# Loads of the FFN's weight tiles issued from two engines instead of one

## The chip, the cores and the metric

The kernel runs on the 8 cores of one Trainium2 chip. Each core has TensorE (PE in the profile), VectorE (DVE), ScalarE (ACT), GpSimd (POOL) and SyncE (SP), and 16 DMA engines. Every core computes 64 of the 512 rows of the sequence and reads all weights; nothing is exchanged between cores. The time is device microseconds of the slowest core, the median of the runs.

## The reference

One encoder layer in float32, sequence 512, width 2048. The part that the change touches is the last one:

```
h = h + concat(deltanet, window_attention) @ w_out        # 2048 x 2048
h = h + memory_cross_attention(rmsnorm(h), rmsnorm(mem))
f = rmsnorm(h)
h = h + (silu(f @ w_gate) * (f @ w_up)) @ w_down          # 2048 x 5632, twice, and 5632 x 2048
out = rmsnorm(h)
```

The three matrices of the FFN are 138 MB of weights, and each core reads all of them.

## The kernel before

Weights come in tiles of 128 partitions by 1024 floats (512 KB), numbered in the order in which TensorE uses them. The FFN's tiles are 168 to 431. `ffn_events` (line 315) writes that order out for all engines. The hidden width of 5632 is cut into 11 blocks. A block has 8 gate tiles (`g`), 8 up tiles (`up`) and, one block behind, 8 down tiles (`dn`). Among them stand `ge` and `ue` (the block's gate and up sums leave PSUM, on ScalarE and VectorE), and `ft` (TensorE transposes both into another PSUM bank, ScalarE applies silu into `gT`, VectorE multiplies into `hid`). `ft` of a block stands after the second gate tile of the next block; its down tiles stand after the next block's up tiles. In the last block the order is `g` 400 to 407, `up` 408 to 415, `dn` of block 9 with `ft` of block 10 after its second tile (417), and `dn` of block 10, 424 to 431. The residual and the norm ahead of the FFN (`residual_events(1)`) lie beside the last tiles of the memory's output projection and the first gate tiles.

A tile is used whole by `pass_halves` (line 557 is its matmul): two matmuls of 64 rows by 512 columns. The profile shows four rows of 128x512 for each tile. They bump the semaphore `mm_done` once per tile.

The tiles live in a ring of 35 slots during the FFN (`RING`, built by `ring_plan`): tile n takes the slot of tile n - 35. Every tile is loaded by `w_load` (line 496), which waits in this order, on the engine that issues:

```
sp.wait_ge(S("mm_done"), last + 1)            # TensorE is through the slot's last tile
if n >= N_IN: sp.wait_ge(*landed(n - N_IN))   # tile n - 16 has landed
sp.dma_start(raw_tile(n), src)                # line 512 in the profile
```

All loads are issued by SyncE in the order of tiles, in `sync_all`. ScalarE's program for the FFN is the loop over `ffn_events()` at the end of `scalar_post`: the residual's square and norm, `ge` (line 1586, writes `gsb`) and the silu (line 1591, writes `gT`). ScalarE, like each engine, works through its list in order and stands at a wait until it is met.

Of the kernel before, what the change touches and what calls it, by code (L numbers as in the profile page):

```python
# [104 lines left out]
N_FFN = N_OM + 2 * MH  # L105
# [7 lines left out]
def ring_plan():  # L113

    plan, free, slots = [], deque((slot, -1) for slot in range(R_RAW)), R_RAW
    for n in range(N_END):
        for slot in range(GROWTH.get(n, 0)):
            free.insert(slot, (slots + slot, -1))
        slots += GROWTH.get(n, 0)
        plan.append(free.popleft())  # L120
        free.append((plan[-1][0], n))
    return plan


RING = ring_plan()
SLOTS_MORE = sum(GROWTH.values())


# [178 lines left out]
def beside(tiles, groups):  # L307

    out = []
    for n in range(max(len(tiles), len(groups))):  # L310
        out += tiles[n:n + 1] + (groups[n] if n < len(groups) else [])
    return out


def ffn_events():


    ahead, behind = residual_events(1)
    out = [("om", e) for e in range(MH)] + beside([("om", MH + e) for e in range(MH)], ahead)
    for j in range(FF_BLOCKS):  # L320
        for e in range(8):
            out.append(("g", 8 * j + e))
            if j == 0:
                out += behind[e] if e < len(behind) else []
            elif e == 1:
                out.append(("ft", j - 1))
        for e in range(8):
            out.append(("up", 8 * j + e))
            if e == 0:
                out.append(("ge", j))  # L330
        out.append(("ue", j))
        if j:
            for e in range(8):
                out.append(("dn", 8 * (j - 1) + e))
                if j == FF_BLOCKS - 1 and e == 1:
                    out.append(("ft", j))
    down = [("dn", 8 * (FF_BLOCKS - 1) + e) for e in range(8)]
    ahead, behind = residual_events(2)
    return out + down[:4] + beside(down[4:], ahead) + behind


def ffn_tile(kind, e):

    j, r = divmod(e, 8)
    if kind == "dn":
        return N_FFN + (24 * (j + 1) + 8 if j < FF_BLOCKS - 1 else 24 * FF_BLOCKS - 8) + r
    return N_FFN + (24 * j - 8 if j else 0) + (8 if kind == "up" else 0) + r


def build(nc, a, out):  # L350
# [137 lines left out]
    def raw_tile(n):  # L488
        slot = RING[n][0]
        return w_raw[:, slot, 0:wide(n)] if slot < R_RAW else w_more[slot - R_RAW][:, 0:wide(n)]  # L490

    def landed(n):

        return S(f"w_in{n % N_IN}"), 16 * (n // N_IN + 1)

    def w_load(sp, n, src):
        _, last = RING[n]
        if last >= N_OUT:
            sp.wait_ge(S("mm_done"), last + 1)
        elif last >= 0:  # L500
            sp.wait_ge(S("lo_done"), last + 1)
        elif n == N_MKV + R_RAW:
            sp.wait_ge(S("mm_done"), N_MKV)
        elif n == N_OUT + 7:
            sp.wait_ge(*once("y_tr"))
        elif n == N_OUT + 22:
            sp.wait_ge(*once("sy_tr"))
        elif n == N_OUT + 27:
            sp.wait_ge(S("mm_done"), N_OUT)
        if n >= N_IN:  # L510
            sp.wait_ge(*landed(n - N_IN))
        sp.dma_start(raw_tile(n), src).then_inc(landed(n)[0], 16)

    class Ahead:

# [734 lines left out]
    def scalar_residual(act, kind, e, st):  # L1250
        r, b = divmod(e, 2)
        if kind == "sq":
            if e == 4:
                nc.scalar.preload_act_table_set(LN_EXP)
            act.wait_ge(S("h_add"), e + 1)
            if r:
                act.wait_ge(S("h_ss"), r)
            act.activation(junk[:, b, :], Q["h"][:, b, :], ACT.Square, accum_out=st[:, b:b + 1]).then_inc(S("h_sq"), 1)
        elif kind == "rs":
            act.wait_ge(S("h_ss"), e + 1)  # L1260
            after(act_own, act, act.activation(st[:, 5:6], ps[(5, 2, 3)[e]][:, 0:1], ACT.Ln, bias=eps[:, 0:1], scale=1.0 / D))
            act.activation(st[:, 6:7], st[:, 5:6], ACT.Exp, scale=-0.5).then_inc(S("h_rs"), 1)
        elif kind == "out" and b == 0:
            act.wait_ge(S("h_rs"), 3)
            act.wait_ge(S("fin"), 1)
            act.activation(fin[:, 0, :], fin[:, 0, :], ACT.Copy, scale=st[:, 6:7]).then_inc(S("out_done0"), 1)
# [222 lines left out]
    def scalar_post(act, ahead, st):  # L1489
# [88 lines left out]
        for kind, e in ffn_events():  # L1578
            if kind in RESIDUAL:
                scalar_residual(act, kind, e, st)  # L1580
            elif kind == "ge":
                act.wait_ge(S("mm_done"), ffn_tile("g", 8 * e + 7) + 1)
                if e:
                    act.wait_ge(S("ft"), e)
                act.wait_ge(S("h_rs"), 2)
                act.activation(FB["gsb"][:, :], ps[4 + 2 * e % 3][:, :], ACT.Copy, scale=st[:, 6:7]).then_inc(S("ge"), 1)
            elif kind == "ft":
                act.wait_ge(S("ft"), e + 1)
                if e:
                    act.wait_ge(S("ff_hid"), e)  # L1590
                act.activation(FB["gT"][:, :, :].rearrange("p c t -> p (c t)"), ps[7][:, 0:4 * OWN], ACT.Silu).then_inc(S("ff_silu"), 1)  # L1591
# [116 lines left out]
    def sync_all(sp):  # L1708
        sp.dma_start(prm[:, :], a["prm"]).then_inc(S("prm_in"), 16)
        sp.dma_start(wg[:, :, :], a["wg"]).then_inc(S("wg_in"), 16)  # L1710
        sp.dma_start(xo_raw[:, :, :], a["xs"][:, :, WIN - EDGE:WIN + OWN + EDGE]).then_inc(S("xo_in"), 16)
        for q in range(4):
            w_load(sp, q, a["w_dn"][q])
            sp.dma_start(x_raw[:, 4 * q:4 * q + 4, :], a["xd"][:, 4 * q:4 * q + 4, :]).then_inc(S(f"x_in{q}"), 16)
        sp.dma_start(cst[:, :], a["cst"]).then_inc(S("cst_in"), 16)

        def plain(n0, count, name):
            for n in range(count):
                w_load(sp, n0 + n, a[name][n])

        for n in range(4, N_Z + 4):
            w_load(sp, n, a["w_dn"][n] if n < N_Z else a["w_z"][n - N_Z])
        sp.wait_ge(S("mm_done"), N_Z)
        for n in range(4, KD):
            w_load(sp, N_Z + n, a["w_z"][n])
            if n in (7, 11):
                q = n // 4 - 1
                sp.dma_start(XS["xs_raw"][:, 8 * q:8 * q + 8, :], a["xs"][:, 8 * q:8 * q + 8, :]).then_inc(S(f"x_in{q}"), 16)
        plain(N_Q, KD, "w_q")
        sp.wait_ge(S("kn"), H)  # L1730
        sp.dma_start(bias[:, :, :], a["bias"]).then_inc(S("bias_in"), 16)
        sp.dma_start(wmask[:, :], a["wmask"]).then_inc(S("bias_in"), 16)
        for n in range(4):
            w_load(sp, N_SKV + n, a["w_skv"][n])
        sp.wait_ge(S("xs_lo"), KD)
        for q in range(2):
            sp.dma_start(MM["mem_raw"][:, 8 * q:8 * q + 8, :], a["mem"][:, 8 * q:8 * q + 8, :]).then_inc(S(f"x_in{q}"), 16)
        for n in range(4, KD // 2):
            w_load(sp, N_SKV + n, a["w_skv"][n])
        plain(N_MKV, KD, "w_mkv")  # L1740
        for n in range(2 * KD):
            if n == 10:
                sp.wait_ge(*once("y_tr"))
                for half, rows in enumerate(half_rows):
                    sp.dma_start(Q["h"][rows, :, :], by_quarters(a["xo"])[half]).then_inc(S("h_in"), 16)
            w_load(sp, N_OUT + n, a["w_out"][n])
        plain(N_QM, KD // 2, "w_qm")
        plain(N_OM, 2 * MH, "w_om")
        for kind, e in ffn_events():
            if (kind, e) == ("dn", 0):  # L1750
                sp.wait_ge(*once("mo"))
                for half, rows in enumerate(half_rows):
                    sp.dma_start(gfin[rows, :, :], by_quarters(a["gfin"])[half]).then_inc(S("gfin_in"), 16)
            if kind in ("g", "up", "dn"):
                w_load(sp, ffn_tile(kind, e), a[{"g": "w_g", "up": "w_up", "dn": "w_down"}[kind]][e])
        for b in range(2):
            sp.wait_ge(S(f"out_done{b}"), 1)
            for half, rows in enumerate(half_rows):
                c0 = (2 * b + half) * 512
                sp.dma_start(out[:, c0:c0 + 512], fin[rows, b, :]).then_inc(S("out_dma"), 16)  # L1760
        sp.wait_ge(S("out_dma"), 4 * 16)
# [109 lines left out]
```

## Time and profile before

| | |
|---|---|
| median of 3 runs | 1105.71 us (1104.77 to 1126.45) |
| the profiled execution | 1112.08 us, of which the slowest core's span is 1110.3 us |
| spans of the 8 cores in it | 1096.6 to 1110.3 us |
| mean granted TensorE clock of the cores | 0.920 to 0.972 |
| TensorE busy | 944.5 us, 85% |
| VectorE, ScalarE, GpSimd busy | 409.7, 299.5, 127.8 us |
| queue of SyncE's loads | 231.51 MB, 64.7% of 16 engines' span |

The page is of core 6, the slowest. Busy times are shares of the whole span and mix stages that are bound by different things; the 40 slices and the stretches tell the stages apart. A load's row shows SyncE's issuing instruction; its time to landing is a view of its own.

### The profile page before, as it was taken

How to read it: one execution, taken by the hardware profiler on the slowest of the kernel's cores; microseconds unless marked ns; L12 is line 12 of the kernel's file. 1: busy time of each engine (PE TensorE's matmuls, PEld its weight loads, DVE VectorE, ACT ScalarE, POOL GpSimd, SP SyncE). 2: the span in 40 equal slices, each digit the busy share in tenths (PEclk: the TensorE clock that was granted, in tenths of full speed). 3: DMA queues.
4: the chain of work that ended last, by engine and by line, in shares of the span. 5: the costliest groups of instructions: out<-in, count | busy, mean ns of one | idle time of the engine just before them, and what ended most of it. 6: DMA issues, size and time to landing. Idle time of an engine off the chain costs nothing.

```text
span 1110.3 us, 15816 instructions; the slowest of 8 cores (1096.6 to 1110.3 us)
## 1 busy us (share of the span) xinstructions
PE 944.5 (85%) x6356; PEld 573.5 (52%) x6356; DVE 409.7 (37%) x804; ACT 299.5 (27%) x543; POOL 127.8 (12%) x224
## 2 busy tenths in 40 slices
PE   3999899989999997988989998999877777677675
PEld 2787787777777775657977734333211112121121
DVE  5864555555574747785465401000000000000001
ACT  5552425252524344665144402100000000000001
POOL 5521101121111110202080000000000000000000
PEclk9888788999999998898999986788799999999999
DMA  8521111221212207786273999999999999999996
GB/s 262 183 67 58 57 58 58 58 87 44 71 58 73 71 22 233 222 260 207 77 228 97 310 321 329 344 328 326 339 321 346 326 323 338 326 342 330 326 342 212
DMA packets 67112, 232.51 MB, mean 209 GB/s; under 512 B 9312, under 2 KB 9568, under 8 KB 66016
## 3 DMA queue, kind: packets, MB, share of 16 engines
q1 hardware_dynamic: 67040, 231.51, 64.7%
q8 instruction: 50, 0.82, 0.3%
q14 instruction: 22, 0.18, 0.1%
HBM read 230.95 MB, written 0.52 MB: 208 GB/s over the span
## 4 chain that ended last, share of the span: by engine, by line
PE 48%; DMA 30%; DVE 9%; ACT 8%; issue 3%; SPq 1%; ACTq 0%
DMA w_more<-w_down 12%; PE ps L557 10%; DMA w_more<-w_up 6%; PE ps L565 6%; PE ps L627 6%; DMA w_more<-w_g 5%; PE ps L568 5%; PE ps L566 5%; DMA w_raw<-w_up 3%; DVE w_lo L536 2%; ACT w_hi L530 2%; DMA w_raw<-w_down 2%; PE ps L735 1%; DVE kT L1025 1%; PE ps L729 1%
## 5 line engine op out<-in xcount | busy, mean ns | idle before, releaser
L557 PE MATMUL ps<-w_more,n 128*64 128x512 f32 x592 | 160.1, 651 | 38.7 <-DMA w_more<-w_up 22.6
L536 DVE TENSOR_TENSOR w_lo<-w_raw,w_hi 128x768 fp32r<-128x768 f32 (+1 forms) x113 | 126.8, 1122 | 105.8 <-ACT w_hi L530 105.5
L565 PE MATMUL ps<-xhl,w_hi 128*128 128x512 f32 x256 | 123.3, 482 | 17.5 <-DVE w_lo L536 17.3
L530 ACT ACTIVATE w_hi<-w_raw 128x768 fp32r<-128x768 f32 (+1 forms) x113 | 105.0, 933 | 84.2 <-PE ps L592 57.0
L557 PEld LDWEIGHTS ps<-w_more,n 128*64 128x64 f32 x592 | 36.8, 143 | 152.9 <-DMA w_more<-w_up 62.1
L557 PE MATMUL ps<-w_more,hid 128*64 128x512 f32 x304 | 83.3, 636 | 34.2 <-DMA w_more<-w_down 33.8
L566 PE MATMUL ps<-xhl,w_hi 128*128 128x512 f32 x256 | 106.4, 416 | 0.0
L568 PE MATMUL ps<-xhl,w_lo 128*128 128x512 f32 x256 | 106.3, 415 | 0.0
L1681 DVE TENSOR_SCALAR usb<-ps,st 128x512 f32<-128x512 f32 x11 | 8.3, 751 | 196.3 <-PE ps L557 196.3
L1591 ACT ACTIVATE gT<-ps 128x256 f32<-128x256 f32 x11 | 4.2, 384 | 282.3 <-PE ps L1475 282.3
L565 PEld LDWEIGHTS ps<-xhl,w_hi 128*128 128x128 f32 x256 | 52.0, 203 | 34.0 <-issue 22.5
L557 PEld LDWEIGHTS ps<-w_more,hid 128*64 128x64 f32 x304 | 16.4, 138 | 99.6 <-DMA w_more<-w_down 80.8
L1686 DVE TENSOR_TENSOR hid<-gT,ps 128x256 f32<-128x256 f32 x11 | 4.6, 422 | 162.6 <-ACT gT L1591 162.6
L568 PEld LDWEIGHTS ps<-xhl,w_lo 128*128 128x128 f32 x256 | 52.2, 204 | 11.7
L566 PEld LDWEIGHTS ps<-xhl,w_hi 128*128 128x128 f32 x256 | 52.7, 206 | 4.3
L557 PE MATMUL ps<-w_raw,n 128*64 128x512 f32 x144 | 39.5, 649 | 8.6 <-DMA w_raw<-w_up 5.6
L883 ACT ACTIVATE nb<-ps,beta 64x128 f32<-64x128 f32 x56 | 20.3, 363 | 90.9 <-PE ps L729 90.5
L729 PE MATMUL ps<-zb,Z 64*64 64x128 f32 x128 | 27.9, 300 | 17.0 <-DVE zb L1065 9.0
L546 PE MATMUL ps<-w_hi,xq 128*128 128x512 f32 x64 | 32.9, 513 | 1.5 <-DVE w_lo L536 1.4
L627 PE MATMUL ps<-T,A 64*64 64x64 f32 x720 | 32.4, 228 | 0.9 <-DVE T L1054 0.9
L592 PE MATMUL ps<-xq,w_lo 128*128 128x68 f32 x128 | 32.7, 256 | 0.0
L735 PE MATMUL ps<-nb,kd 128*128 128x128 f32 x112 | 25.8, 314 | 7.6 <-ACT nb L883 7.6
(330 smaller groups left out, 1554.2 us busy)
## 6 DMA issues: line engine op xcount, KB each, us to landing
w_more<-w_down SPq DMA_DIRECT2D x76, 512.0 KB, 18.7
w_more<-w_up SPq DMA_DIRECT2D x73, 512.0 KB, 18.9
w_more<-w_g SPq DMA_DIRECT2D x70, 512.0 KB, 19.3
w_raw<-w_dn SPq DMA_DIRECT2D x64, 384.0 KB, 3.2
w_more<-w_out SPq DMA_DIRECT2D x26, 512.0 KB, 10.8
w_raw<-w_g SPq DMA_DIRECT2D x18, 512.0 KB, 19.0
w_raw<-w_z SPq DMA_DIRECT2D x16, 512.0 KB, 4.8
w_raw<-w_q SPq DMA_DIRECT2D x16, 512.0 KB, 4.6
```

Of the source, the lines that this page charges most:

```text
L530: act.activation(w_hi[:, n % R_W, 0:wide(n)], raw_tile(n), ACT.Copy).then_inc(S("hi_done"), 1)
L536: dve.tensor_tensor(w_lo[:, n % R_W, 0:wide(n)], raw_tile(n), w_hi[:, n % R_W, 0:wide(n)].bitcast(F32), ALU.subtract).then_inc(S("lo_done" ...
L546: pe.matmul(ps[bank][:, :], x_own, parts[0][:, c0:c0 + 512], start=start, stop=False)
L557: ins = pe.matmul(ps[bank][half_rows[half], :], x_half, w[:, half * 512:(half + 1) * 512], start=start, stop=stop)
L565: pe.matmul(o, wh, h_, start=start and clears, stop=False, skip_group_check=skip)
L566: pe.matmul(o, wh, l_, start=False, stop=False, skip_group_check=skip)
L568: ins = pe.matmul(o, wl, h_, start=False, stop=stop, skip_group_check=skip)
L592: ins = pe.matmul(ps[2][:, 0:BW], parts[1][:, 0:DH], xq[:, k, 0:BW], start=False, stop=sp_, skip_group_check=True)
L627: return eight(bank, lambda o, c, half, rows: pe.matmul(o, left[rows, c, :], right[rows, c, :], start=True, stop=True))
L729: pe.matmul(ps[7][rows, P:2 * P], Z_of(hp)[rows, e // 2, :], B["zb"][rows, e % 2, :], start=True, stop=True)\
L735: pe.matmul(ps[7][:, 2 * P:3 * P], B["kd"][:, hp, e // 2, :], B["nb"][:, e % 2, :], start=True, stop=True)\
L883: act.activation(dst, ps[7][rows, P:2 * P], ACT.Copy, scale=B["beta"][rows, e // 2, h:h + 1]).then_inc(S("new"), 1)
```

## The change

ScalarE issues 115 of the 264 FFN loads: the odd tiles from 203 on, whose slot was last held by an FFN tile. `NEXT_IN` maps an FFN tile to the odd tile that takes its slot next, 35 later. In ScalarE's loop, at the place of a tile in that map, stands the load of its successor, with the same two waits. SyncE skips these tiles and issues the rest in the order as before.

```
 RING = ring_plan()
+NEXT_IN = {last: n for n, (_, last) in enumerate(RING) if last >= N_FFN and n % 2}
+BY_ACT = set(NEXT_IN.values())
...
+    def ffn_load(engine, n):
+        at = {ffn_tile(kind, e): (kind, e) for kind, e in ffn_events() if kind in ("g", "up", "dn")}
+        kind, e = at[n]
+        w_load(engine, n, a[{"g": "w_g", "up": "w_up", "dn": "w_down"}[kind]][e])
...
             if kind in RESIDUAL:
                 scalar_residual(act, kind, e, st)
+            elif kind in ("g", "up", "dn"):
+                if ffn_tile(kind, e) in NEXT_IN:
+                    ffn_load(act, NEXT_IN[ffn_tile(kind, e)])
             elif kind == "ge":
...
-            if kind in ("g", "up", "dn"):
-                w_load(sp, ffn_tile(kind, e), a[{"g": "w_g", "up": "w_up", "dn": "w_down"}[kind]][e])
+            if kind in ("g", "up", "dn") and ffn_tile(kind, e) not in BY_ACT:
+                ffn_load(sp, ffn_tile(kind, e))
```

ScalarE's list at the start of the FFN, before. L1258 is the residual's square, L1261 and L1262 make the norm's factor, L1586 is `ge`, L1591 the silu:

```order
L1258 ACTIVATE junk,st<-h 128x512 x2
L1261 ACTIVATE st<-ps,eps 128x1
L1262 ACTIVATE st<-st 128x1
L1586 ACTIVATE gsb<-ps,st 128x512
L1591 ACT_TABLE_LOAD
L1591 ACTIVATE gT<-ps 128x256
```

The same place after the change (the file is some lines longer: the square is L1265, the norm's factor L1268 and L1269, `ge` L1596, a load L514):

```order
L1265 ACTIVATE junk,st<-h 128x512
L514 DMA w_more_163<-w_down 128x1024
L514 DMA w_more_165<-w_down 128x1024
L1265 ACTIVATE junk,st<-h 128x512
L514 DMA w_more_155<-w_down 128x1024
L1268 ACTIVATE st<-ps,eps 128x1
L1269 ACTIVATE st<-st 128x1
L514 DMA w_raw<-w_g 128x1024 x2
L1596 ACTIVATE gsb<-ps,st 128x512
L514 DMA w_more_167<-w_g 128x1024
L514 DMA w_more_169<-w_g 128x1024
L514 DMA w_more_171<-w_up 128x1024
```

The two squares are now parted by two loads, and the first `ge` stands behind five loads in all, the first silu behind nine.

SyncE's list where it first skips tiles (203, 205, ...), before:

```order
L1753 DMA gfin_147<-gfin 64x2x512 x2
L512 DMA w_more10_160<-w_down 128x1024
L512 DMA w_more11_161<-w_down 128x1024
L512 DMA w_more12_162<-w_down 128x1024
L512 DMA w_more13_163<-w_down 128x1024
L512 DMA w_more14_164<-w_down 128x1024
L512 DMA w_more15_165<-w_down 128x1024
L512 DMA w_more4_154<-w_down 128x1024
L512 DMA w_more5_155<-w_down 128x1024
L512 DMA w_more6_156<-w_g 128x1024
```

and after:

```order
L1763 DMA gfin_147<-gfin 64x2x512 x2
L514 DMA w_more10_160<-w_down 128x1024
L514 DMA w_more11_161<-w_down 128x1024
L514 DMA w_more12_162<-w_down 128x1024
L514 DMA w_more14_164<-w_down 128x1024
L514 DMA w_more4_154<-w_down 128x1024
L514 DMA w_more6_156<-w_g 128x1024
```

The number at the end of a name is the buffer's. The loads into 163 and 165 (tiles 203 and 205) and into 155 (tile 207) are gone from SyncE's list; what stays keeps its order.

## Rows read from the trace of the kernel before

**Rows 1.** The page, parts 1 and 2 (40 slices of 27.8 us).

```profile
PE 944.5 (85%) x6356; PEld 573.5 (52%) x6356; DVE 409.7 (37%) x804; ACT 299.5 (27%) x543; POOL 127.8 (12%) x224
...
PEclk9888788999999998898999986788799999999999
DMA  8521111221212207786273999999999999999996
GB/s 262 183 67 58 57 58 58 58 87 44 71 58 73 71 22 233 222 260 207 77 228 97 310 321 329 344 328 326 339 321 346 326 323 338 326 342 330 326 342 212
```

**Rows 2.** Stretches; busy us and count by engine, clock, DMA share, GB/s.

```profile
700.00:780.00 80.00, 77.03 (x304) 25.81 (x302) 5.86 (x9) 6.03 (x12) 0.00 (x0) 0.81 1.00 331
780.00:1080.00 300.00, 220.85 (x890) 55.94 (x891) 9.38 (x16) 8.57 (x16) 0.00 (x0) 0.98 1.00 333
```

**Rows 3.** The same stretch on core 1.

```profile
780.00:1080.00 300.00, 220.52 (x894) 54.98 (x890) 9.38 (x16) 9.86 (x17) 0.00 (x0) 0.98 1.00 333
```

**Rows 4.** Short stretches near the end, same columns.

```profile
1040.00:1050.00 10.00, 5.88 (x24) 1.19 (x24) 0.00 (x0) 0.00 (x0) 0.00 (x0) 1.00 1.00 294
...
1070.00:1080.00 10.00, 7.71 (x30) 1.64 (x31) 0.75 (x1) 0.00 (x0) 0.00 (x0) 1.00 1.00 346
```

**Rows 5.** Line L512, 780:1080; issue ns min/median/max, who waited.

```profile
L512 SPq DMA_DIRECT2D w_more<-w_down x62: 381/1197/4310, 793.4 to 1079.8; - x62
...
  PEld ps L557: 203.0, 157
  PE ps L557: 80.8, 152
...
DMA to landing us min/median/max: 17.2/19.0/21.7
```

**Rows 6.** Line L512, 560:606.

```profile
L512 SPq DMA_DIRECT2D w_more<-w_out x4: 327/328/328, 586.1 to 600.4; - x4
...
DMA to landing us min/median/max: 3.5/7.1/13.2
```

**Rows 7.** Chain of waits, 840:1110.3; start, us, what.

```profile
1060.99 17.69 DMA w_more<-w_down
...
1080.31 20.58 DMA w_more<-w_down
1100.88 0.04 issue
1100.92 1.10 PE ps L557 x4
```

**Rows 8.** Timeline of SyncE, 640:700; start, us, instruction.

```profile
664.13 9.40 SPq L512 DMA_DIRECT2D w_more<-w_g  x6
```

**Rows 9.** Timeline, 700:735, all engines.

```profile
706.16 3.33 PE L557 MATMUL ps<-w_more,n 128*64 128x512 f32 x12
...
707.11 0.63 ACT L1258 ACTIVATE junk<-h 128x512 f32<-128x512 f32 x1 [4.32 <-DVE h L1277]
...
713.41 0.69 PE L1247 MATMUL ps<-st,cst 128*128 128x1 f32 x4
...
716.41 0.69 ACT L1586 ACTIVATE gsb<-ps,st 128x512 f32<-128x512 f32 x1 [1.77 <-PE ps L557]
...
717.24 9.63 PE L557 MATMUL ps<-w_more,n 128*64 128x512 f32 x36
```

**Rows 10.** Timeline, 744:752.

```profile
743.84 8.58 PE L557 MATMUL ps<-w_more,hid 128*64 128x512 f32 x32
```

**Rows 11.** Timeline, 800:830.

```profile
828.59 1.94 PE L557 MATMUL ps<-w_more,n 128*64 128x512 f32 x8
```

**Rows 12.** Timeline, 1078:1110.3.

```profile
1078.73 1.08 PE L557 MATMUL ps<-w_more,hid 128*64 128x512 f32 x4 [0.25 <-DMA w_more<-w_down]
...
1081.66 1.08 PE L557 MATMUL ps<-w_more,hid 128*64 128x512 f32 x4
```

## The prediction, made before the changed kernel ran

> **What bounds the kernel now.** Read the page's 40 slices first [rows 1]. From slice 24 on the DMA line reads 9 in every slice but the last and the kernel moves 310 to 346 GB/s, while TensorE falls from 9 to 6 or 7 tenths. The FFN is the part bound by its weights, although the busy share of TensorE over the whole span (85%) suggests otherwise. The stretches say it sharply: from 780 to 1080 us the 16 DMA engines are busy for a share of 1.00 at 333 GB/s, and TensorE for 220.85 of 300 us [rows 2]. Core 1 shows the same rate [rows 3]. One tile of 512 KB (524,288 bytes) at 333 GB/s takes 1.574 us; this is the beat of the FFN.
>
> Next, is the issuing the bottleneck? SyncE's load takes 1197 ns at the median and up to 4310 ns in the FFN [rows 5], 328 ns where the queue is nearly empty [rows 6]. So SyncE is busy throughout, but with being held: 19.0 us from issue to landing [rows 5] over 1.574 is 12 tiles outstanding. When twelve tiles wait in front of a load, issuing it sooner does not land it sooner. The readers stand at the landing (203.0 us of weight loads and 80.8 us of matmuls waited for these loads [rows 5]), and the chain ends with a DMA that lands at 1100.88, one tile of matmuls of 1.10 us, and the residual, norm and store up to 1110.3 [rows 7].
>
> **The change, part by part.**
> 1. *Issue.* 115 loads (odd tiles 203 to 431) go from SyncE to ScalarE; 149 FFN loads stay. 115 times 0.33 to 1.2 us [rows 5, 6] is 38 to 138 us of SyncE's sequencer freed and of ScalarE's used. Bytes and tiles are the same. Gain: nothing, because the 12 tiles outstanding cover it; without that cover it would be worth at most the excess of an issue over the beat, and 1.2 us is under 1.574.
>
> 2. *Rate.* From tile 203 two queues feed the same 16 engines: 229 tiles times 1.574 = 360 us. No stretch before has two load queues, so I bound it by the best and worst ten microseconds near the end, 346 and 294 GB/s [rows 4]: 13.5 us faster, 48 us slower. I take 333, which both cores hold over 300 us [rows 2, 3]: a difference of 0. The Trainium skill (DMA: Bandwidth & Descriptors, Issuing engines are not separate DMA queues) says that loads of several issuers interleave on the same 16 engines and that spreading them saves only issue time; that agrees with the share of 1.00 and speaks against any gain. The same page (Bandwidth) puts the HBM limit at about 358 GB/s for a core, an estimate of at most 25 us for the 360 us.
>
> 3. *Order of landing.* This is the term I expect to see. ScalarE loads tile n when TensorE is through n - 35 and n - 16 has landed. Tile 168 was issued at 664.13 [rows 8], so it lands about 19.0 us later and tile 187, 19 beats on, at 713; TensorE is through tile 168 at about 707 [rows 9]. At 713 ScalarE issues 203 into an empty queue, while SyncE has 12 tiles (188 to 199) outstanding and 200 to 202 to come, before its first skipped tile. If the engines serve both queues evenly, ScalarE gets one tile (203, 205, ...) for each second landing of these 15: seven odd tiles, 203 to 215, are in when SyncE's queue comes to 204. From there each queue has its own window of eight, so the lead of seven tiles stays: an odd tile lands some 7 x 2 x 1.574 = 22 us ahead of its even neighbour. DMA stays full; slots do (16 outstanding and 7 landed early is 23 of 35).
> At the end the odd queue is empty first, and the last seven even tiles (418 to 430) land alone, one per 1.574 us, each opening two tiles for TensorE. Two tiles back to back cost 1.94 against 1.08 for one [rows 11, 12], so 0.86 each at a granted clock near 1. Three terms: 7 x (1.72 - 1.574) = 1.0 us; the partner of the last tile, 0.9 us; and the transposes after tile 417, which put 2.93 us between the starts of 417 and 418 [rows 12], so 2.1 us over a tile, now without spare beats to make it up. Sum 4.0 us. At the slower pace of 700 to 780 (8.58 us for eight tiles [rows 10], 1.05 each, clock 0.81 [rows 2]) it is 7 x 0.53 + 1.05 + 2.5 = 7 us. With no lead it is 0. I take 4, the clock being 1.00 in the last rows [rows 4].
>
> 4. *ScalarE's other work behind its loads.* It issues in order. The square of the second half of h (707.11) now stands behind loads 203 and 205, which wait for the landing of 187 and 189, so it runs at about 717; TensorE's sum that needs it ran at 713.41, and stalls for 4 to 5 us. The first gate eviction (716.41) stands behind 207, 209 and 211, so behind the landing of 195. From the landing of 189 that is six more tiles of SyncE's queue and three of ScalarE's, 14 us, so about 731, against a need after tile 185, at 726.9 [rows 9]. Two stalls of some 5 us. They are hidden: TensorE is then computing tiles that landed some 20 us before, and gains 1.574 - 1.05 = 0.5 us on each. If that backlog were gone, they would cost about 10 us. In later blocks the lead helps: the load ahead of an eviction waits for an odd tile that came 22 us early. SyncE's gfin loads and its stores keep their places.
>
> Sum: 0 + 0 + 4.0 + 0 = +4.0 us. The profiled execution of 1112.08 would become 1116; it lies 6.4 us over the median of the runs shown, so the forecast is 1105.7 + 4 = **1110 us**.
>
> **The rivals.**
> A. *No lead, the same rate* (0.22). The queues are served in the order of issue, or the second queue changes nothing: 1106 us. The share of 1.00 speaks for it; nothing speaks against it but that two queues with work must be arbitrated somehow. It is also how it looks if the edit only moves the issue. The Trainium skill (DMA: Bandwidth & Descriptors, Queues, rings and completion order) has each engine go round its queues packet by packet, which favours the lead; no row here shows two load queues.
> B. *Two queues move more* (0.15). More requests at once fill gaps in reading. At 346 GB/s: 1105.7 - 13.5 + 4 = 1096 us; over 2% needs a gain of 26 us in 360, so 359 GB/s, which no slice reaches.
> C. *Two queues move less* (0.12), as two distant tiles are read by turns. Over 2% from 18 us in 360 (with the 4), below 317 GB/s; at 294, 1105.7 + 48 + 4 = 1158 us. A slice of 310 to 346 speaks for small changes only.
> D. *ScalarE's issue becomes the bound* (0.06), the slower side. It has 12 loads in each block of 24 tiles, 37.8 us, so it decides from 37.8/12 = 3.15 us per issue. SyncE's median is 1.2 but its longest is 4.3 [rows 5], and a held ScalarE also holds back the gate's eviction and silu, so that TensorE frees slots late; that bites once TensorE is 35 - 16 = 19 tiles behind. At 3.5 us per issue, 115 x 3.5 = 402 us for 360: 1105.7 + 42 = 1148 us. Against it: long issues were a full queue's, and each queue's window is now eight tiles, not twelve.
>
> **How the numbers follow.** Forecast 0.45, A 0.22, B 0.15, C 0.12, D 0.06. The forecast's own range is 1105 to 1114 (a lead worth 0 to 7 us; the lowest run lay 1 us under the median). The range for 8 in 10 reaches into B and C to a rate 2.5 to 4% off: 1097 to 1125. 2% is 22 us, about what a measurement of this kernel can tell from no change. Faster by that: half of B, 0.07. Slower: half of C and most of D, 0.10. Within: 0.83.
>
> **What would show it.** DMA still at a share of 1.00 and 333 GB/s from 780 to 1080 and the last landing within 3 us of its place (term 2); time to landing about 16 x 1.574 = 25 us and short issues on both engines (term 1); w_down's odd tiles landed before the even ones and matmuls in runs of eight per wait, with the last landing followed by two tiles (term 3); the first gate eviction near 731 (term 4). A DMA share under 0.97 in the FFN or a packet rate off by 6% would make the prediction wrong; waits of TensorE on gsb or gT at each block would point to D.

## The result and the profile after

The change gave 1111.25 us (median of 9 runs) against 1105.71 us for the kernel before (9 runs). The ratio is 1.0045, 95% interval 1.0026 to 1.0064: about 5 us slower, well within 2%. The forecast was 1110 us. One run of each kernel (1126.45 and 1155.35 us) was in a slower state of the chip and does not enter the ratio.

The page of the changed kernel, parts 1, 2, 3 and 6 (core 5, span 1109.3 us), beside [rows 1]:

```profile
PE 886.2 (80%) x6356; PEld 559.4 (50%) x6356; DVE 409.4 (37%) x804; ACT 299.1 (27%) x543; POOL 127.8 (12%) x224
...
PEclk9999999999999996989999998689999999999999
DMA  8522212121212209666184999999999999999994
GB/s 252 179 80 58 72 48 82 45 86 44 75 56 73 77 2 298 210 224 209 58 266 127 323 334 324 340 319 330 338 322 335 328 331 336 319 331 336 330 336 152
...
q1 hardware_dynamic: 50480, 171.21, 47.9%
q10 hardware_dynamic: 16560, 60.30, 16.5%
...
w_more<-w_up SPq DMA_DIRECT2D x43, 512.0 KB, 25.2
w_more<-w_down SPq DMA_DIRECT2D x41, 512.0 KB, 25.3
w_more<-w_g SPq DMA_DIRECT2D x40, 512.0 KB, 25.3
w_more<-w_down ACTq DMA_DIRECT2D x35, 512.0 KB, 25.4
```

A second load queue, q10, carries 60.30 MB: ScalarE's 115 tiles. The DMA line is full over the FFN as before. Landing takes 25.2 to 25.5 us where it took 18.7 to 19.3, so 16 tiles are outstanding, not 12.

Stretches, with the columns of [rows 2, 4]: busy us and count of PE, PEld, DVE, ACT and POOL, then clock, DMA share and GB/s:

```profile
700.00:780.00 80.00, 56.77 (x252) 20.59 (x252) 3.00 (x5) 5.30 (x10) 0.00 (x0) 0.87 0.99 328
780.00:1080.00 300.00, 199.25 (x880) 63.27 (x880) 8.63 (x15) 8.57 (x16) 0.00 (x0) 0.99 1.00 331
```
```profile
1080.00:1090.00 10.00, 7.29 (x40) 3.40 (x40) 1.17 (x2) 1.67 (x2) 0.00 (x0) 1.00 0.98 302
1090.00:1100.00 10.00, 8.27 (x40) 2.64 (x38) 1.38 (x2) 0.72 (x2) 0.00 (x0) 1.00 0.30 122
```

From 780 to 1080 the share is 1.00, at 331 GB/s instead of 333. The last ten microseconds have changed: TensorE is busy for 8.27 us while DMA has nearly nothing left (0.30). Before, TensorE waited for tiles until the end.

The issues of line L514 from 780 to 1080 (ns min/median/max, first and last start):

```profile
L514 SPq DMA_DIRECT2D w_more<-w_down x33: 327/328/332, 786.8 to 1078.4; - x33
L514 ACTq DMA_DIRECT2D w_more<-w_down x28: 334/334/347, 781.4 to 1065.2; - x28
...
DMA to landing us min/median/max: 18.9/25.6/27.3
```

Neither engine is held by its queue any more: 328 and 334 ns where SyncE's median was 1197 [rows 5].

The chain of waits at the end (start, us, what), to be read against [rows 7]:

```profile
1065.40 27.01 DMA w_more<-w_down
1092.40 0.04 issue
1092.45 8.83 PE ps L564 x40
1101.28 0.02 issue
```

The chain no longer ends with a landing and one tile. It leaves the DMA at 1092.40, when tile 422 is in, and goes through 8.83 us of matmuls without a wait, ten tiles in a row (x40). The timeline of TensorE just before (start, us, instruction, idle before and its releaser) shows the transposes after tile 417, and that TensorE had caught up with the landings again behind them, since it waited for tiles 420 and 422:

```profile
1083.82 1.10 PE L1482 MATMUL ps<-cst,gsb 128*128 128x64 f32 x8
...
1088.78 1.94 PE L564 MATMUL ps<-w_raw,hid 128*64 128x512 f32 x8 [1.10 <-DMA w_raw<-w_down]
1092.45 8.80 PE L564 MATMUL ps<-w_more,hid 128*64 128x512 f32 x40 [1.73 <-DMA w_more<-w_down]
```

From each landing in the trace: the odd tile 431 was in at 1092.22, and 424, 426, 428 and 430 landed alone at 1093.44, 1094.73, 1096.02 and 1097.28. The last matmul ended 4.0 us after that, where it had been 1.15 us.

The same sums over all 8 cores (mean of the cores; the beat is the time from the landing of tile 187 to the last landing, over 244; the lead is how much earlier an odd tile lands than the even one ahead of it):

| | beat | lead | last landing to last matmul |
|---|---|---|---|
| before | 1.5895 us | -1.6 us (in order) | 1.15 us |
| the change | 1.6032 us | 11.8 us | 3.53 us |

The tail explains 3.53 - 1.15 = 2.4 us. The beat would explain 244 x 0.0137 = 3.3 us, but it rests on one execution of each.

The lead was not there from the start at this size. On core 5 it was 28.8 us for tile 203 and 12.9 us for tile 227, and stayed between 10.7 and 14.1 us from there to tile 419.

ScalarE at the start of the FFN (timeline: start, us, instruction, idle before and its releaser), against [rows 9]:

```profile
704.35 3.68 ACTq L514 DMA_DIRECT2D w_more<-w_down  x2
708.41 0.63 ACT L1265 ACTIVATE junk<-h 128x512 f32<-128x512 f32 x1 [23.06 <-DMA w_more<-w_g]
...
712.68 0.33 ACTq L514 DMA_DIRECT2D w_more<-w_down  x1
...
722.73 0.69 ACT L1596 ACTIVATE gsb<-ps,st 128x512 f32<-128x512 f32 x1 [9.17 <-PE ps L564]
...
741.18 1.28 ACT L1601 ACT_TABLE_LOAD   x1 [17.76 <-DMA w_more<-w_g]
```
```profile
709.18 1.01 PE L1254 MATMUL ps<-st,cst 128*128 128x1 f32 x4 [15.27 <-ACT junk L1265]
...
723.47 1.10 PE L1482 MATMUL ps<-cst,gsb 128*128 128x64 f32 x8 [1.18 <-ACT gsb L1596]
...
743.41 9.15 PE L564 MATMUL ps<-w_more,hid 128*64 128x512 f32 x32 [5.78 <-DVE hid L1696]
```

The square stands behind loads 203 and 205 and starts at 708.41. TensorE's sum waits for it: 15.27 us idle (12.6 to 15.5 us on the eight cores). The first eviction, at 722.73, holds TensorE for 1.18 us only. The first silu stands behind nine loads and runs at 742.47; the first down tiles need it, and start at 743.41 after 5.78 us idle. On the same core before the change TensorE waited for neither; at the down tiles it waited 1.65 us for a landing:

```profile
693.44 0.61 PE L1247 MATMUL ps<-st,cst 128*128 128x1 f32 x4
...
727.32 5.01 PE L557 MATMUL ps<-w_more,hid 128*64 128x512 f32 x16 [1.65 <-DMA w_more<-w_down]
```

### The profile page after: what moved, and what is told of

It is laid out like the page before. It is cut to its first block, busy times and chain, and to the rows that moved or that the text cites. A ratio compares the mean times of both kernels' runs of the same rounds, so it can differ in the third digit from the quotient of the medians.

```text
span 1109.3 us, 15816 instructions; the slowest of 8 cores (1100.8 to 1109.3 us)
## 1 busy us (share of the span) xinstructions
PE 886.2 (80%) x6356; PEld 559.4 (50%) x6356; DVE 409.4 (37%) x804; ACT 299.1 (27%) x543; POOL 127.8 (12%) x224
## 3 DMA queue, kind: packets, MB, share of 16 engines
q10 hardware_dynamic: 16560, 60.30, 16.5%
## 4 chain that ended last, share of the span: by engine, by line
DMA 36%; PE 36%; DVE 13%; ACT 10%; issue 4%; SPq 1%; ACTq 0%
DMA w_more<-w_down 12%; DMA w_more<-w_g 11%; DMA w_more<-w_up 7%; PE ps L564 7%; PE ps L634 6%; PE ps L572 5%; DVE w_lo L543 3%; PE ps L575 3%; PE ps L573 3%; ACT w_hi L537 2%; DMA w_raw<-w_g 2%; DMA w_raw<-w_up 2%; DMA w_raw<-w_dn 2%; DVE kT L1032 2%; DVE vT L1032 2%
## 5 line engine op out<-in xcount | busy, mean ns | idle before, releaser
L564 PE MATMUL ps<-w_more,n 128*64 128x512 f32 x592 | 141.3, 601 | 53.6 <-DMA w_more<-w_up 33.2
L572 PE MATMUL ps<-xhl,w_hi 128*128 128x512 f32 x256 | 119.3, 466 | 20.9 <-DVE w_lo L543 20.3
L564 PE MATMUL ps<-w_more,hid 128*64 128x512 f32 x304 | 76.0, 629 | 48.0 <-DMA w_more<-w_down 42.3
L573 PE MATMUL ps<-xhl,w_hi 128*128 128x512 f32 x256 | 102.8, 402 | 0.0
L575 PE MATMUL ps<-xhl,w_lo 128*128 128x512 f32 x256 | 102.8, 401 | 0.0
L564 PEld LDWEIGHTS ps<-w_more,hid 128*64 128x64 f32 x304 | 20.6, 141 | 102.2 <-DMA w_more<-w_down 51.1
L572 PEld LDWEIGHTS ps<-xhl,w_hi 128*128 128x128 f32 x256 | 49.3, 193 | 38.0 <-issue 26.0
L575 PEld LDWEIGHTS ps<-xhl,w_lo 128*128 128x128 f32 x256 | 49.4, 193 | 11.6
L573 PEld LDWEIGHTS ps<-xhl,w_hi 128*128 128x128 f32 x256 | 49.8, 194 | 4.1
L736 PE MATMUL ps<-zb,Z 64*64 64x128 f32 x128 | 27.2, 293 | 20.9 <-DVE zb L1067 11.5
L1596 ACT ACTIVATE gsb<-ps,st 128x512 f32<-128x512 f32 x11 | 7.6, 688 | 113.7 <-PE ps L564 62.0
## 6 DMA issues: line engine op xcount, KB each, us to landing
w_more<-w_up SPq DMA_DIRECT2D x43, 512.0 KB, 25.2
w_more<-w_g ACTq DMA_DIRECT2D x30, 512.0 KB, 25.5
w_more<-w_up ACTq DMA_DIRECT2D x30, 512.0 KB, 25.5
w_more<-w_out SPq DMA_DIRECT2D x26, 512.0 KB, 10.7
```

The costliest lines, as they stand in the source:

```text
L564: ins = pe.matmul(ps[bank][half_rows[half], :], x_half, w[:, half * 512:(half + 1) * 512], start=start, stop=stop)
L572: pe.matmul(o, wh, h_, start=start and clears, stop=False, skip_group_check=skip)
L573: pe.matmul(o, wh, l_, start=False, stop=False, skip_group_check=skip)
L575: ins = pe.matmul(o, wl, h_, start=False, stop=stop, skip_group_check=skip)
L736: pe.matmul(ps[7][rows, P:2 * P], Z_of(hp)[rows, e // 2, :], B["zb"][rows, e % 2, :], start=True, stop=True)\
```

## The experiments

The theory: DMA stays the bound, and the change loses at the end, where the odd tiles' lead leaves TensorE two tiles per landing, and perhaps a little more by a lower rate of two queues. The rivals: it is all rate; or it is ScalarE's work held behind its loads. In the diffs `w_load` is line 498 of the changed kernel. Each group of four ran on one chip, and its ratios are to runs of the kernel before on that chip.

**Both queues kept in step** (an attempt to remove the lead):

```
         if n >= N_IN:
             sp.wait_ge(*landed(n - N_IN))
+        if n >= min(BY_ACT) + N_IN + 1:
+            sp.wait_ge(*landed(n - N_IN - 1))
```

> Two queues as in the change, but from tile 220 on a load also waits for the landing of n - 17, a tile of the other queue, so neither queue can run ahead. Theory (the loss is 2.4 us of tail, from odd tiles that land 12 us early, and 3.4 us of a slightly slower landing rate with two queues): lead under 4 us, last matmul 1.2 to 2 us after the last landing instead of 3.5, landing rate still near 1.603 us per tile, time +3 us, ratio about 1.003. Rival 1 (all of the loss is the lead): ratio 1.000. Rival 2 (the loss comes from ScalarE's evictions held behind its loads): loads now wait longer, so the ratio is 1.006 or more.

Measured: ratio 1.0047 (1.0015 to 1.008), lead 11.3 us, tail 3.43 us, beat 1.5899 us. The lead, the thing to be removed, was still there, so this run can't part lead from rate. The issues show why:

```profile
w_more<-w_up SPq DMA_DIRECT2D x43, 512.0 KB, 25.1
w_more<-w_down SPq DMA_DIRECT2D x41, 512.0 KB, 25.3
w_more<-w_g SPq DMA_DIRECT2D x40, 512.0 KB, 25.1
w_more<-w_down ACTq DMA_DIRECT2D x35, 512.0 KB, 15.1
```

The wait for the late even tile shortened ScalarE's queue from 25 to 15 us, but it was never empty. In this run and in the change (10.7 to 14.1 us over 190 tiles) two queues that were never empty advanced evenly, and the lead stayed as it was made. That the leading queue must run dry for the lead to go is inferred: the lead shrank only between tiles 203 and 227, where ScalarE's queue held two tiles or fewer until 217 had been issued.

The run does speak to the rival of ScalarE's held work. ScalarE's loads now wait longer, and its silu behind them stops TensorE in each block (780 to 1080, core 1: who waited for whom, us in total, times, longest):

```profile
PEld ps L566 <- DVE hid L1698: 51.0, 8, 6.9
```

The change has no such stop in that stretch; yet beat and tail here are no worse than its own. So 51 us of stops were absorbed by tiles that had already landed, and work of ScalarE held in these blocks is not what made the change slower.

**One queue, 8 outstanding** (the kernel before, with `sp.wait_ge(*landed(n - 8))` added for FFN tiles):

> The kernel before, all loads on SyncE, but each FFN load also waits for the landing of n - 8, so only 8 tiles are outstanding and SyncE is no longer held. Theory (issue and depth are covered, the 16 engines bound the FFN): issue 0.33 us, time to landing 8 x 1.58 = 12.6 us, rate as before (1.589 us per tile), ratio 1.000. Rival (fewer tiles outstanding let engines run dry, so depth matters): rate 1.60 or slower, ratio 1.003 or more. Rival (a held SyncE costs something): ratio under 0.998.

Line L514 of that kernel, 780 to 1080:

```profile
L514 SPq DMA_DIRECT2D w_more<-w_down x59: 327/328/328, 797.6 to 1080.0; - x59
```
```profile
w_more<-w_down SPq DMA_DIRECT2D x76, 512.0 KB, 12.6
```

Ratio 0.9999 (0.997 to 1.0027). SyncE's issue fell from 1197 to 328 ns and landing from 19 to 12.6 us, and the time did not move (beat 1.5829 us). Issuing was never worth anything here.

**Two queues, 12 outstanding** (the change, with a wait for n - 12):

> The change, but each FFN load also waits for the landing of n - 12: two queues with six tiles each, 12 outstanding in all, as many as one queue held before. If the slower rate comes from the number of queues: 1.603 us per tile, tail about 3.5 us, ratio 1.004 to 1.005. If it comes from 16 instead of 12 tiles outstanding: 1.589 us per tile, the tail remains (+2.4 us), ratio 1.002.

Ratio 1.0031 (1.0003 to 1.0059), beat 1.5882, lead 4.9, tail 2.68 us. The smaller window more than halves the lead and takes 0.8 us off the tail: the tail goes with the lead. The two expectations for the ratio lie closer together than the interval. The beat is the one expected if 16 outstanding tiles were the cause, but beats of one kernel differ by as much from trace to trace, as the next runs show.

**The last 24 tiles by SyncE** (`... and n % 2 and n < N_END - 24` in `NEXT_IN`):

> The change, but the last 24 tiles (408 to 431) are all loaded by SyncE; ScalarE loads the odd ones from 203 to 407. Theory: the lead is gone when the last tiles land, so the last matmul ends 1.15 us after the last landing, as before the change; the rate up to there is that of the change, so +3 us, ratio 1.003. Rival (the end is late for another reason, such as ScalarE's place in the last block): ratio 1.0045 as in the change.

TensorE at the end (core 3; timeline, start, us, instruction, idle before):

```profile
1090.67 1.08 PE L564 MATMUL ps<-w_more,hid 128*64 128x512 f32 x4 [0.20 <-DMA w_more<-w_down]
1091.94 1.08 PE L564 MATMUL ps<-w_more,hid 128*64 128x512 f32 x4 [0.19 <-DMA w_more<-w_down]
1093.20 1.08 PE L564 MATMUL ps<-w_more,hid 128*64 128x512 f32 x4 [0.19 <-DMA w_more<-w_down]
```

Single tiles again, each after a wait, with the last landing at 1093.16 on this core. Tail 1.20 us on the mean of the cores, with the lead still 11.5 us up to tile 407 and a beat of 1.5908 us; ratio 1.0028 (0.9997 to 1.0059). So the tail is made by the order of the last landings. The ratio alone would not show it, as its interval holds both 1.003 and the rival's 1.0045; the trace does.

**The kernel before and the change again, on one chip:**

> The kernel before, unchanged, for its trace on the same chip as the next three. Ratio 1.000; its landing rate (time from the landing of tile 187 to the last landing, over 244) is the measure for the others. Theory 1 (two queues are slower): 1.589 or a little less here, and 0.5 to 1% under that of the change on the same chip. Theory 2 (the difference between the two traces was one of executions): no difference.

> The change, unchanged, beside the kernel before. Ratio 1.0045 as measured; tail from the last landing to the last matmul 3.5 us on the mean of the cores against 1.15, odd tiles 12 us ahead. Theory 1 (two queues, 16 outstanding, a slower rate): landing rate 0.5 to 1% slower than that of the kernel before. Theory 2: the same rate, and the ratio no more than the tail's 2.4 us, 1.002.

Before against itself: ratio 0.9981 (0.995 to 1.0012), beat 1.5868. The change: 1.0028 (0.9996 to 1.006), beat 1.5912, lead 11.8, tail 3.46 us. Lead and tail repeat to the tenth. The difference of the beats shrinks from 0.0137 to 0.0044 us, so most of it in the first pair of traces was that pair's. A kernel against itself is off by 0.2%, so a rate effect of 1 or 2 us can't be read from the times of whole kernels. The landing of tile 187, ahead of the first load that moved, lies at 701.6 to 709.9 us on the mean of the cores in different traces; that alone moves a kernel by more. The beats say a little more: on each chip every kernel with two queues had a slower one than the kernel with one queue, 1.5882 to 1.5908 against 1.5829 on the first chip, and 1.5872 to 1.5912 against 1.5868 on this one, the runs below included.

**No lead, no held eviction** (ScalarE's loads stand 12 tiles ahead of use and follow SyncE's landings):

```
-NEXT_IN = {last: n for n, (_, last) in ... }
+NEXT_IN = {n - 12: n for n, (_, last) in ... }
...
+        if n in BY_ACT:
+            sp.wait_ge(*landed(n - 5))
```

> The change with ScalarE's loads standing 12 tiles before their use in its order instead of 35, and each waiting also for the landing of n - 5, a tile of SyncE's queue. So ScalarE's queue runs dry whenever it gets ahead. Theory: lead within 3 us of zero, tail 1.2 to 2.0 us, no eviction of ScalarE held; ratio 1.000 to 1.002, the change without its tail. Rival (the loss is in having two queues): rate still that of the change, ratio 1.003 or more.

Ratio 1.0016 (0.9993 to 1.004), beat 1.5892, tail 1.62 us. The odd tiles now land 4 us late rather than 12 early, a little outside what was expected. TensorE no longer waits for ScalarE at the start of the FFN (690 to 760 us, cores 0, 3 and 6). With the lead gone 0.16% is left of the loss, with an interval from no loss to 0.4%; about 0.5 us of it is the tail that remains (1.62 against 1.15 us).

**ScalarE held hard** (the same wait for n - 5, loads left at their places 35 tiles ahead):

> The change with ScalarE's loads where the change has them (35 tiles ahead) but each waiting also for the landing of n - 5. It holds ScalarE's evictions and silu behind late landings: the silu of a block comes at the landing of a tile about 14 tiles after the one for which TensorE needs it. Theory (ScalarE's order costs nothing until TensorE is 19 tiles behind, save at the end): TensorE stalls once in each block, DMA stays at a share of 1.00 and the landing rate is unchanged; only the last block shows, about 8 to 13 us after the last landing, ratio 1.007 to 1.011. Rival (each held eviction lands on the path): more than 50 us slower, ratio over 1.04.

Ratio 1.0124 (1.0087 to 1.0161), tail 14.57 us, beat 1.5872. Waits and stretches of core 6 (who waited for whom, us in total, times, longest; then the columns of [rows 2]):

```profile
DVE hid L1698 <- ACT gT L1603: 286.2, 8, 37.9
...
ACT gT L1603 <- DMA w_more<-w_up: 120.6, 5, 25.4
...
PEld ps L566 <- DVE hid L1698: 59.3, 8, 9.8
```
```profile
780.00:1080.00 300.00, 234.95 (x915) 85.22 (x911) 8.66 (x16) 8.57 (x16) 0.00 (x0) 0.78 1.00 333
...
1100.00:1120.00 20.00, 19.65 (x76) 8.01 (x72) 2.10 (x4) 2.39 (x4) 0.00 (x0) 0.75 0.02 8
```

TensorE is stopped once in each block, 8 times and up to 9.8 us, 59.3 us in all. DMA is still at a share of 1.00 and 333 GB/s, and only the last block shows: from 1100 to 1120 DMA has a share of 0.02 and TensorE works 19.65 us of 20. The end in the timeline:

```profile
1083.03 13.57 ACTq L516 DMA_DIRECT2D w_more<-w_down  x5
1096.71 0.38 ACT L1603 ACTIVATE gT<-ps 128x256 f32<-128x256 f32 x1 [17.96 <-DMA w_more<-w_down]
...
1104.92 0.38 ACT L1603 ACTIVATE gT<-ps 128x256 f32<-128x256 f32 x1 [7.25 <-PE ps L1484]
```
```profile
1084.66 8.32 PE L566 MATMUL ps<-w_more,n 128*64 128x512 f32 x38
1097.60 3.68 PE L566 MATMUL ps<-w_more,hid 128*64 128x512 f32 x8 [4.62 <-DVE hid L1698]
```

The silu for the down tiles of block 9 stands behind ScalarE's last five loads, until 1096.71; TensorE idles 4.62 us and starts the last 16 tiles at 1097.60. So ScalarE's order does cost, but only where no later wait for DMA absorbs it. Tail and ratio came out a little above what was expected (8 to 13 us, at most 1.011). The granted clock of 0.75 accounts for a part: the two tiles at 1097.60 took 3.68 us, where two tiles take 1.94 us at a clock near 1 [rows 11].

**The loads alone.** To measure the disputed rate by itself, the FFN's loads without any other work; this kernel leaves out the whole layer and computes nothing:

```
def load(engine, mine):
    for n in range(1056):                    # the 264 FFN tiles, four times over, 32 slots
        if n % QUEUES != mine: continue
        if n >= 16: engine.wait_ge(*landed(n - 16))
        if DEPTH < 16 and n >= DEPTH: engine.wait_ge(*landed(n - DEPTH))
        engine.dma_start(ring[:, n % 32, :], source(n)).then_inc(landed(n)[0], 16)
```

> The FFN's weight loads alone, on all 8 cores: 1056 tiles of 512 KB (the 264 tiles four times over) into a ring of 32 slots, all issued by SyncE, each waiting for the landing of n - 16; no compute, the output is not the reference's. It is the base for the next three: at 1.57 to 1.59 us per tile 1660 to 1685 us. Both theories expect that.

> The loads alone, even tiles issued by SyncE and odd ones by ScalarE, 16 outstanding. Theory 1 (two queues move less): 0.3 to 0.9% over the one-queue version, 5 to 15 us. Theory 2 (the rate is that of the 16 engines, whatever the queues; the slower rate in the change's first trace was one execution's): within 0.2%, 3 us.

> The loads alone, one queue, 8 tiles outstanding instead of the 12 at which the queue holds SyncE. If depth costs rate (fewer outstanding is faster): up to 0.4% under the one-queue version. If not: within 0.2% of it.

> The loads alone, two queues with six tiles each, 12 outstanding. If the number of queues costs: as the two-queue version with 16. If the 16 outstanding cost: as the one-queue version with 12. If neither: within 0.2% of all three.

| queues | outstanding | median of 6 runs | lowest to highest |
|---|---|---|---|
| 1 | 12 (held by the queue) | 1673.44 us | 1672.96 to 1676.19 |
| 1 | 8 | 1678.78 us | 1675.17 to 1682.77 |
| 2 | 16 | 1680.02 us | 1677.83 to 1683.38 |
| 2 | 12 | 1681.11 us | 1680.61 to 1682.21 |

Stretches of the one-queue version and of the two-queue version with 16 (POOL's busy time, clock, DMA share, GB/s):

```profile
100.00:1600.00 1500.00, 0.00 (x0) 1.00 1.00 334
```
```profile
100.00:1600.00 1500.00, 0.00 (x0) 1.00 1.00 333
```

The runs of one queue at 12 and of two queues don't overlap: two queues cost 6.6 us in 1673.4, 0.39%, and 0.46% at 12 outstanding. So it is not the 16 outstanding. One queue with 8 missed both of its expectations: it was 0.32% slower than with 12, and its runs overlap those of two queues with 16. In the whole kernel the same limit of 8 cost nothing (ratio 0.9999, and the fastest beat of all). So the number of queues is not the only thing that matters, and what does it inside the DMA engines stays open. A share of 1.00 in each hides it. On the 360 us in which the change has two queues, 0.39% is 1.4 us: an estimate, since TensorE and the rest stood still in these runs.

## Why the prediction was right, and where it was not

*Issue (worth nothing).* Right. SyncE is no longer held (328 ns), and with one queue and short issues the ratio is 0.9999.

*Rate (0 taken).* A small miss. The Trainium skill (DMA: Bandwidth & Descriptors, Issuing engines are not separate DMA queues) says that spreading loads over issuers brings no bandwidth; the runs agree, and show a loss of 0.39% with the loads alone, by the estimate above 1.4 us here. The bounds of 13.5 faster and 48 slower were far wider than the effect.

*Order of landing (+4 us).* The mechanism was right, and its size was put together from terms that were off. The step that failed is "so the lead of seven tiles stays". Seven odd tiles were in when SyncE's queue came to 204 (215 landed at 740.66, 202 at 741.58), but ScalarE's queue then held no other load: 217 was issued at 740.33, only on the landing of 201, and took 8.9 us to land. The lead settled at 11.8 us, under four tiles, not at 22. So four even tiles landed alone, not seven. On core 5 the three terms of the sum come out so. Four pairs of tiles took 4 x 1.77 us while those four landings came 1.04, 1.29, 1.29 and 1.26 us apart, 4.9 us in all, not 1.574 each: 2.2 us, where the prediction had 1.0. The partner of the last tile cost 0.7 us (1.77 against 1.10), where it had 0.9. The transposes after tile 417 cost nothing, where it had 2.1: TensorE waited for tile 420 and for tile 422 after them, so there was spare time left to make them up. The tail grew by 2.4 us on the mean of the cores (2.9 on core 5), not by 4.0.

*ScalarE's work behind its loads (hidden).* Right in that it stays hidden: the DMA share is 0.99 from 700 to 780 and 1.00 after it. Wrong in size, time and place. I worked it out from core 6, whose granted clock was 0.81 in that stretch [rows 2], and which came to the sum only at 713.41 [rows 9]. On core 5 TensorE is at the sum at 693.44, so there the stall was 15.27 us and not 4 to 5; the eviction came at 722.73, not 731, and held TensorE for 1.18 us; the other stall of some 5 us came at the first silu (5.78 us), which the prediction did not name. TensorE then made up the time on tiles that had long landed. The held version shows where cover ends: in the last block.

*The sum.* 2.4 us of tail, shown by moving the last 24 tiles back, and 1.4 us of rate, estimated from the loads alone, are 3.8 us. The measured 5.0 us has an interval of 2.9 to 7.1 us and holds that; the remaining 1.2 us are not settled. The forecast of +4 was near because two errors partly cancel: a tail taken too long by 1.6 us, and a rate loss of some 1.4 us taken as zero. That part of its nearness is luck. Two readings are slightly off and change neither the forecast nor a chance: eight tiles in 8.58 us are 1.07 us each, not 1.05, which would put the upper end of the third term at 7.6 us, and the full DMA line starts in slice 23, not 24.

*The rivals.* A (no lead, 1106 us) falls to the lead of 11.8 us, and B (two queues move more) to the loads alone. C (two queues move less) has the right sign, but 0.39% is far from the 18 us at which it would count as slower. D (ScalarE's issue as the bound) falls to its 334 ns, where 3.15 us was the point at which it would decide. A measurement of 1106 would have looked much like A, and only the landing times tell them apart.

## What to carry to other kernels

A sequencer that is held at each load for a full queue is not a bottleneck: divide the time to landing by the time per tile, and if many tiles are outstanding and the DMA share is 1.00, as here, do not expect a gain from issuing on a second engine. Two queues do change the order of landing: here the queue that started empty got ahead and stayed ahead for as long as neither ran dry, so hand the last tiles to one queue, in the order of use. Work that is delayed on an engine that now also issues is free only while a later wait absorbs it: look at the last block, where none follows.

## What was not expected of the hardware

Where ScalarE was held hard, TensorE worked in longer runs between stops of up to 9.8 us, with 234.95 us busy of 300 against 220.85 before, and its granted clock in that stretch was 0.78 against 0.98 (0.74 to 0.79 against 0.98 to 1.00 on the eight cores), so part of the time at the lower of its two levels (1.2 and 2.4 GHz). With TensorE working in runs of two tiles it came out either way: 0.98 to 1.00 on the eight cores in the first trace of the change, 0.92 or 0.93 on six of them in its second. The runs "kept in step" and "two queues, 12 outstanding" have the stops in each block too, up to 7.8 and 10.0 us, and 0.84 to 0.90. At a DMA share of 1.00 the lower clock cost no time: their beats are 1.5899 and 1.5882 us.

With the loads alone, the same tiles took 1673.4 us from one queue with 12 outstanding, and 1678.8 to 1681.1 us in the three other ways, each at a DMA share of 1.00 and 332 to 334 GB/s.
